# A small VectorE step (`pay`) moved from after chunk 11 to chunk 8 of each wide unit of a mixture of experts

**Profiler page.** One profiled execution on the slowest core, in us unless ns is written; L12 is line 12 of the kernel. 1 busy time (PEld: TensorE's weight loads), 2 busy tenths in 40 slices (PEclk: granted clock), 3 DMA queues, 4 the chain that ended last, 5 costly groups with the idle time before them and its releaser, 6 DMA issues. The chain is left out here.

```text
span 3286.9 us, 48161 instructions
## 1 busy us (share of the span) xinstructions
PE 3128.9 (95%) x18755; PEld 2353.5 (72%) x18755; DVE 2092.9 (64%) x2561; ACT 1597.1 (49%) x1943; POOL 211.2 (6%) x202
## 2 busy tenths in 40 slices
PE   8998799999999999999999999999999999999998
PEld 6876567584757474748768777788887776778886
DVE  6745759484848494939468866665437876566544
ACT  4414437473747373737366355444326536444422
POOL 0000001121212121211000000000000000000000
PEclk9998999999999999999999999999999999999999
DMA  4103259999999999998122111232322221123331
GB/s 152 59 33 97 78 195 361 411 398 412 376 409 389 410 386 406 396 408 347 63 86 73 66 45 39 84 96 97 105 81 77 71 70 34 54 86 100 96 106 61
DMA packets 117744, 600.96 MB, mean 183 GB/s; under 512 B 19490, under 2 KB 23090, under 8 KB 67138
## 3 DMA queue, kind: packets, MB, share of 16 engines
q1 hardware_dynamic: 105442, 580.57, 46.5%
q0 software_dynamic: 12096, 17.40, 2.1%
HBM read 582.62 MB, written 27.33 MB: 186 GB/s over the span
## 5 line engine op out<-in xcount | busy, mean ns | idle before, releaser
L2820 DVE TENSOR_TENSOR wl<-raw,wh 128x2048 fp32r<-128x2048 f32 x174 | 397.0, 2288 | 86.5 <-ACT wh L2733 86.1
L2733 ACT ACTIVATE wh<-raw 128x2048 fp32r<-128x2048 f32 x174 | 333.3, 1917 | 149.1 <-PE pu L2634 82.5
L4725 ACT ACTIVATE w_high<-w_raw 128x1024 fp32r<-128x1024 f32 (+1 forms) x114 | 131.2, 1151 | 320.1 <-PE acc L4697 161.1
L2632 PE MATMUL pu<-wh,Xh 128*128 128x512 f32 x640 | 263.0, 411 | 16.2 <-DVE wl L2820 16.2
L4772 DVE TENSOR_TENSOR w_low<-w_raw,w_high 128x1024 fp32r<-128x1024 f32 (+1 forms) x114 | 152.4, 1337 | 184.8 <-PE ps L4655 99.5
L2633 PE MATMUL pu<-wl,Xh 128*128 128x512 f32 x640 | 256.3, 401 | 0.0
L2634 PE MATMUL pu<-wh,Xl 128*128 128x512 f32 x640 | 256.3, 400 | 0.0
L4677 PE MATMUL ps<-x_high,w_high 128*128 128x512 f32 x656 | 255.2, 389 | 0.0
L4678 PE MATMUL ps<-x_low,w_high 128*128 128x512 f32 x656 | 255.2, 389 | 0.0
L3529 PE MATMUL acc<-x_high,w_high 128*128 128x512 f32 x528 | 218.5, 414 | 1.5 <-ACT hq L3935 1.5
L3530 PE MATMUL acc<-x_low,w_high 128*128 128x512 f32 x528 | 206.4, 391 | 0.0
(11 more groups left out here) (918 smaller groups left out, 7183.0 us busy)
## 6 DMA issues: line engine op xcount, KB each, us to landing
raw<-in_exp_w SPq DMA_DIRECT2D x234, 1024.0 KB, 15.9
y<-in_exp_w SPq DMA_DIRECT2D x78, 1024.0 KB, 14.5
more_raw<-in_exp_w SPq DMA_DIRECT2D x72, 1024.0 KB, 14.6
w_raw<-in_w_in SPq DMA_DIRECT2D x100, 512.0 KB, 3.4
w_raw<-in_w_up SPq DMA_DIRECT2D x82, 512.0 KB, 3.7
w_raw<-in_w_down SPq DMA_DIRECT2D x32, 704.0 KB, 4.1
w_raw<-in_w_out SPq DMA_DIRECT2D x32, 384.0 KB, 3.1
kv_raw<-in_w_mem_kv SPq DMA_DIRECT2D x16, 512.0 KB, 3.7
```

The lines of the kernel that those rows point to most:

```text
L2632: nc.tensor.matmul(o, lh[:, k, :], wh[:, m % PARTS, c], start=(m >= 8 and kh == 0 and kk == 0), stop=False)
L2733: nc.scalar.activation(wh[:, m % PARTS, :], piece, ACT.Copy).then_inc(w_high, 1)
L2820: nc.vector.tensor_tensor(wl[:, m % PARTS, :], slot_of(n, m)[0], wh[:, m % PARTS, :], ALU.subtract).then_inc(w_low, 1)
```

**Old kernel.**

| | before |
|---|---|
| time, median of 3 (range) | 3288.54 us (3285.39 to 3294.43) |
| the profiled execution's own time | 3288.54 us |
| its span | 3286.9 us |
| TensorE matmul busy | 3128.9 us (95%) |
| TensorE weight load busy | 2353.5 us (72%) |
| VectorE busy | 2092.9 us (64%) |
| ScalarE busy | 1597.1 us (49%) |
| GpSimd busy | 211.2 us (6%) |
| mean granted TensorE clock | 0.983 of full speed |

**Reference program.**

```python
def _moe_ffn(x2d, router_w, router_b, w_gu, b_gu, w_down, b_down):
    logits = (x2d @ router_w + router_b).astype(jnp.float32)
    top_val, top_idx = lax.top_k(logits, TOP_K)          # 4 of 32 experts
    gate = jax.nn.softmax(top_val, axis=-1)
    ...
    def expert_block(args):
        xblk, e = args
        hg, hl = jnp.split(xblk @ w_gu[e] + b_gu[e], 2, axis=-1)
        hg = jnp.minimum(hg, SWIGLU_LIMIT)
        hl = jnp.clip(hl, -SWIGLU_LIMIT, SWIGLU_LIMIT)
        glu = hg * jax.nn.sigmoid(hg * SWIGLU_ALPHA)
        return ((hl + 1.0) * glu) @ w_down[e] + b_down[e]
    ...
    y = (yb * row_gate[:, None]).astype(x2d.dtype)
    return jnp.zeros((t + 1, d), x2d.dtype).at[row_tok].add(y)[:t]
```

**Modification.** In a wide unit, `pay` for the following unit stood behind all twelve chunks. It now stands in chunk 8, behind that chunk's low part and ahead of `turned_low`, where pairs have had it all along. Its wait on `returned` goes with it. The three small operations of `pay` and the wait's value stay as they were.

```diff
@@ -2891,7 +2891,7 @@
                                 select(following)
                             if m == 5:
                                 index(following.at, 1 - n.odd)
-                            if m == 8 and n.pair:
+                            if m == 8:
                                 pay(following.at, 1 - n.odd, following.pair)
                         if m in (5, 9):
                             gated(n, (m - 5) // 4)
@@ -2899,8 +2899,6 @@
                             valued(n, (m - 6) // 4)
                         if m == 8 and not n.pair:
                             turned_low(n.wide, 0)
-                    if not n.last and not n.pair:
-                        pay(following.at, 1 - n.odd, following.pair)
```

**Estimate beforehand.** In wide units TensorE was taken as busy without gaps, with VectorE nearly as full. Units behind a pair 45, plus wide units before a pair 6, minus weights 6, gave 45 us: from 3288 to 3333 us, range 3314 to 3348.

**After the run.** New time over old: 1.0074, so slower.

| | before | after |
|---|---|---|
| time, median (range) | 3293.67 us (3285.39 to 3295.39, 8 runs) | 3314.66 us (3308.42 to 3331.54, 8 runs) |
| ratio to before, 95% interval | | 1.0074 (1.0051 to 1.0097) |
| profiled execution's own time | 3288.54 us | 3309.0 us |
| its span | 3286.9 us | 3307.4 us |
| mean granted TensorE clock | 0.983 | 0.981 |

The kernel became 0.74% slower by the ratio, 0.0074 x 3293.67 = 24 us; the two medians lie 21.0 us apart and the two profiled executions 20.5 us. The time before is now the median of 8 executions, 5 us above the median of the first 3. The page's head says nothing of where the time went: the busy times moved by 5 us at most.

What follows compares the result with a forecast made beforehand.

Steps and rivals of the forecast that it cites:

- The wait of VectorE: Chunk 8 of units behind a pair: VectorE arrives at 1145.41, the second store lands about 1153.2, a standstill of about 7.8 us.
- That TensorE has no room for it: Units behind a pair: VectorE's delay, less slack and small idle times, costs TensorE about 7.5 us, six times: 45 us.
- The wide unit before a pair: VectorE waits 1.7 us there until the eight biases are issued; about 1 us reaches TensorE, six times: 6 us.
- The give-back: Start of units behind a pair: weights arriving while VectorE stands may shorten the weight wait, 1 us each, 6 us off.
- The foretold way to "not slower": VectorE's lead over TensorE and early weights absorb the whole wait, time stays 3288 us; the same 0.05, faster 0.02.
- The 0.4 us of slack: Chunk 9 behind a pair: second activation ends 1152.72, TensorE transposes it 1153.11; held to speak against "not slower".

**Why the prediction was right in its direction and its cause, and about twice too large.**

The mixture of experts runs in wide units (one expert each) and pairs (two small experts each), each fed by weight chunks of 1 MB; six of the wide units come right behind a pair, and only these have two output stores to wait for. The change puts the small step that prepares the next unit's gate weights and row numbers, with its wait for the output stores, into chunk 8 of each wide unit instead of behind chunk 11, the last. The kernel became 0.74% slower (3293.67 to 3314.66 us, ratio 1.0074, interval 1.0051 to 1.0097). **The main cause is the wait for the second output store in the six units behind a pair.** VectorE reaches the step 6.5 to 7.4 us before that store has landed, and its chunks 9 to 11 stand behind it. The unit grows from 34.6 to 41.5 us, 41 us over six. With only those six units put back the time was that of the kernel before (ratio 0.9995, interval 0.9985 to 1.0004), and with the step in chunk 8 everywhere but four buffer columns, so that there was nothing to wait for, too (1.0004, interval 0.9994 to 1.0013).

Some 24 of these 41 us came back in the rest of the loop, because the arrival of the weights limits it there, so that the mixture became 17.4 us longer and the kernel 21 us (medians) to 24 us (ratio). The forecast was a loss of 45 us, from 3288.54 to 3333 us, in a range of 3314 to 3348. **That the measured 3314.66 us lies in this range is luck.** It does so by 0.7 us, and only since the kernel before measured 5 us higher in 8 executions than in the 3 that the forecast started from: 1.0074 x 3288.54 = 3313 us would have been outside.

**The wait of VectorE, foretold as 7.8 us: right, and a little too long.** It was 6.54 to 7.35 us. The forecast took the issue of the second store and about 12.3 us to landing, from the 11.0 to 12.8 us in the trace before; in the changed kernel VectorE went on 11.4 us after the issue in the unit that was looked at, where it had stood 6.86 us.

**That TensorE has no room for it, a loss of 7.5 us: right, 6.9 us measured.** The sign was that the second activation ended 0.4 us before TensorE's transposes of it. In the unit that was looked at TensorE first stood 4.8 us at chunk 8 for the low part of the first half, and its matmuls then began 0.43 us apart instead of 0.23 us, at a granted clock of 0.66 over 1160 to 1165 us (a mean of full 2.4 GHz and half speed, 1.2 GHz, after the 4.8 us of standing). That slow stretch cost nothing of its own there: TensorE still came 0.42 us too early for the second activation, and VectorE's chain set the length, as forecast. It was so in the last three of the six units. In the first three the granted clock behind the stop was 0.50 to 0.55 for 5.5 us, and TensorE began the transposes 0.3 to 0.8 us after the activation had ended, without standing; there the slow clock may have cost some tenths of a us, which was not tested. A guess that adds TensorE's stop and the whole of the slow clock on top of VectorE's delay would count the same time twice.

**The wide unit before a pair, foretold as 6 us in all: wrong, about 1 us.** VectorE waited there once in six rounds, 1.33 us; in the others the biases were issued in time. The forecast had read one unit and taken it six times, and that unit was the exception: in the kernel before it is the only one of its kind in which GpSimd stood 10.12 us ahead of its gather, with nothing in the profile to wait for, and 2.50 us more among the biases.

**The give-back, foretold as 6 us: this is the step that failed; it was 24 us in the profiles.** The forecast had 1 us a round for weights that go on arriving while VectorE stands, taken from the short wait for weights at the start of the unit behind a pair. But weights hold the loop up in more places than that one: in the pair, and as idle time that the profile gives to "issue". A round of the kernel before takes in 60 MB of weights in 164 us, and that is what limits it: four kernels with all weights and without the wait behind a pair had nearly the same round, whether TensorE's idle time lay at the head of the round or in the pair. A standing of VectorE lets the loads catch up, so about 4 of its 7 us are time that TensorE would have lost later in the round. In the loop written out the wait cost 14.1 us (3286.31 to 3300.39 us). With the loop written out and half of twelve of each pair's 24 weight chunks left unloaded, so that TensorE no longer stood for weights in the pair, the same wait cost 37.2 us (3246.02 to 3283.17 us). Those 37 us are the wait; the 23 us between 37 and 14 are what hides behind the weights. The sum that the forecast put at 45 + 6 - 6 was 41 + 1 - 24 in the loop, and 3 us outside it that stay unexplained.

**The foretold way to "not slower"**, that the lead of VectorE and weights that are early take up the whole wait: it took up more than half, and not the rest. The 0.4 us of slack spoke rightly against the lead; it said nothing on the weights.

**A theory of the result that fell.** In the profile before, TensorE stood 2.2 to 3.1 us at the heads of the last four rounds, beside instruction packets, and in the changed one it did not. It looked as if the change had been repaid in instruction fetches. With the loop written out those stops are gone from the kernel before and its time fell by 4 us only, because the pair then waited for its weights instead.

**What to carry to other kernels.**

When a wait is moved earlier in an in-order engine, ask when its event comes and when the engine arrives at the new place, for each kind of unit by itself, and in more than one unit of each kind: here one kind in three had the trouble, and a row read from a single unit priced another kind six times too high. A step that is cheap can still carry a dear wait, and two more buffer columns took the wait away at no cost that could be measured (ratio 1.0004). Before a loss on one engine is multiplied by its count, look for a second limit that is nearly as tight over the whole round. Here the signs were DMA engines near a share of 1.0, 398 to 399 GB/s, and a round whose length stayed while TensorE's idle time moved from place to place. The share alone does not tell: it was 1.00 (700 to 1550 us) in the changed kernel too. A delay in front of such a limit is paid only for the part by which it exceeds what the limit was already costing.

**What the runs showed of the hardware.**

The same loop, with the same instructions for TensorE, brought instruction packets on queue q8 in the profiled execution of the kernel before (37 packets, 0.61 MB, between 690 and 1540 us) and none on that queue in that of the changed kernel. The stops at the heads of rounds went with them: four stops with 37 packets, two with 19 when the six units behind a pair were put back, one with 10 when the buffers had four columns, and in the changed kernel neither. The kernel before with its loop written out brought 31 packets and had no such stop, so the packets alone do not make TensorE stand. The Trainium skill, page "Runtime: NRT & Kernel Launch", section "Instruction fetch mechanics", says that instructions are refilled in blocks of 16 KiB; 0.61 MB in 37 packets is 16.5 KB each, and the trace agrees for this queue, while the other instruction queue's packets were of 8 KB (48 packets, 0.39 MB over the whole span of the kernel before). The same section says that a taken branch to a target outside the page window forces a fetch before execution goes on. The stops at the heads in the profile before fit that. In the changed kernel TensorE jumped back from round to round without a packet on that queue. Why one execution fetches and the other does not stays open; it was worth little here, since the weights would have taken the time.
